# A projection chunk with its k tiles in another order, an output split beside it, and six heads' square roots taken together

**Profiler page.** The page is one execution under the profiler, slowest core; times in us unless marked ns, Lnnn a source line. Parts: engine busy times, 40 slices in busy tenths (PEclk is TensorE's granted clock), DMA queues, the critical chain, the costliest instruction groups (busy, mean ns, idle before and its releaser), DMA issues.

```text
span 3201.4 us, 37874 instructions
## 1 busy us (share of the span) xinstructions
PE 3158.3 (99%) x15119; PEld 2612.1 (82%) x15119; DVE 1874.1 (59%) x2085; ACT 1561.0 (49%) x2123; POOL 261.5 (8%) x329
## 2 busy tenths in 40 slices
PE   7999999999999999999999999999999999999999
PEld 6777788888888888878888888888888888888887
DVE  4667754555555668665554555567876445455445
ACT  5656543434444569554443434553455444444344
POOL 0000000000000011010820005830000000000000
PEclk9999999999999999999999999999999999999999
DMA  6444556566566565655656566766555666665664
GB/s 219 139 146 152 189 184 198 179 196 190 185 194 196 169 197 180 208 177 182 194 185 196 187 190 220 236 224 200 176 156 177 191 191 191 185 197 189 192 192 157
DMA packets 324784, 600.61 MB, mean 188 GB/s; under 512 B 33104, under 2 KB 40192, under 8 KB 324352
## 3 DMA queue, kind: packets, MB, share of 16 engines
q1 hardware_dynamic: 321728, 592.94, 59.4%
q10 hardware_dynamic: 2880, 5.24, 0.5%
HBM read 587.09 MB, written 11.01 MB: 187 GB/s over the span
## 4 chain that ended last, share of the span: by engine, by line
PE 94%; DVE 2%; ACT 1%; POOL 1%; DMA 1%; issue 1%; SPq 0%; ACTq 0%; POOLq 0%
PE pair L2004 29%; PE pair L2006 29%; PE pair L2005 29%; PE turn_ps L2035 2%; DVE lo L1234 1%; PE pair L2265 1%; PE pair L2371 0%; PE pair L2372 0%; DMA scratch_r<-rot_o 0%; PE misc_ps L2280 0%; ACT hi L624 0%; DVE xt_l L1502 0%; PE misc_ps L2294 0%; POOL b_pad L2609 0%; POOL rot_t L2473 0%
## 5 line engine op out<-in xcount | busy, mean ns | idle before, releaser
L1234 DVE TENSOR_TENSOR lo<-raw,hi 128x1024 fp32r<-128x1024 f32 x1084 | 1338.5, 1245 | 819.1 <-ACT hi L624 805.8
L624 ACT ACTIVATE hi<-raw 128x1024 fp32r<-128x1024 f32 x1084 | 1134.9, 1057 | 977.3 <-PE pair L2006 966.2
L2004 PE MATMUL pair<-hi,xt_h 128*128 128x512 f32 (+1 forms) x2784 | 1097.8, 394 | 15.4 <-DVE xt_l L1559 4.7
L2006 PE MATMUL pair<-lo,xt_h 128*128 128x512 f32 (+1 forms) x2784 | 1082.9, 389 | 0.0
L2005 PE MATMUL pair<-hi,xt_l 128*128 128x512 f32 (+1 forms) x2784 | 1081.8, 389 | 0.0
L2004 PEld LDWEIGHTS pair<-hi,xt_h 128*128 128x128 f32 x2784 | 523.8, 188 | 131.8 <-issue 15.1
L2006 PEld LDWEIGHTS pair<-lo,xt_h 128*128 128x128 f32 x2784 | 523.5, 188 | 109.8
L2005 PEld LDWEIGHTS pair<-hi,xt_l 128*128 128x128 f32 x2784 | 524.3, 188 | 102.9
L2004 PE MATMUL pair<-hi,ht_h 128*128 128x512 f32 x1504 | 587.2, 390 | 0.0
L2006 PE MATMUL pair<-lo,ht_h 128*128 128x512 f32 x1504 | 585.4, 389 | 0.0
L2005 PE MATMUL pair<-hi,ht_l 128*128 128x512 f32 x1504 | 585.1, 389 | 0.0
(11 more groups left out here) (310 smaller groups left out, 1581.3 us busy)
## 6 DMA issues: line engine op xcount, KB each, us to landing
raw<-in_mlp_w SPq DMA_DIRECT2D x512, 512.0 KB, 4.3
raw<-in_w_gate SPq DMA_DIRECT2D x88, 512.0 KB, 4.4
raw<-in_w_up SPq DMA_DIRECT2D x88, 512.0 KB, 4.2
raw<-in_w_down SPq DMA_DIRECT2D x88, 512.0 KB, 4.6
raw<-in_even_w_in SPq DMA_DIRECT2D x68, 512.0 KB, 3.9
raw<-in_odd_w_in SPq DMA_DIRECT2D x64, 512.0 KB, 4.0
raw<-in_w_in SPq DMA_DIRECT2D x64, 512.0 KB, 4.3
raw<-in_even_w_out SPq DMA_DIRECT2D x32, 512.0 KB, 3.9
```

What stands on the lines that cost most here:

```text
L624: nc.scalar.activation(hi[:, r], raw[:, slot], ACT.Copy).then_inc(sems["hi_ready"], 1)
L1234: nc.vector.tensor_tensor(lo[:, r], raw[:, slot], hi[:, r].bitcast(F32), ALU.subtract).then_inc(sems["lo_ready"], 1)
L2004: nc.tensor.matmul(to, xh[:, t0 + k, tok], h[:, k], start=s, stop=False)
L2006: mm = nc.tensor.matmul(to, xh[:, t0 + k, tok], l[:, k], start=False, stop=e)
```

**Starting point.**

| | before |
|---|---|
| median of 3 executions | 3204.62 us (3204.22 to 3204.67) |
| the profiled execution's own time | 3203.17 us |
| its span, first to last instruction | 3201.4 us |
| mean granted TensorE clock | 0.998 |
| TensorE busy | 3158.3 us (99%) |
| VectorE busy | 1874.1 us (59%) |
| ScalarE busy | 1561.0 us (49%) |
| chain of waits, share by TensorE | 94% |

**Computes.**

```python
def even_mixer(h, w_in, lq1, lk1, lq2, lk2, sub_g, sinks, w_out, lambda_init):
    proj = h @ w_in
    ...
    qa, ka, va, qs, ks, vs = jnp.split(proj, idx, axis=-1)
    a_out = diff_attention(
    ...
    b_out = swa_with_sinks(
    ...
    return jnp.concatenate([a_out, b_out], axis=-1) @ w_out

def diff_attention(q, k, v, lq1, lk1, lq2, lk2, sub_g, lambda_init):
    ...
        p = jax.nn.softmax(s, axis=-1).reshape(B, DIFF_HEADS, 2, Q_BLOCK, S)
        w = p[:, :, 0] - lam * p[:, :, 1]
        return jnp.einsum('bhqk,bkhe->bqhe', w.astype(v.dtype), v)
    ...
    o = rmsnorm(o, sub_g) * (1.0 - lambda_init)
```

**Change tried.** The last input projection chunk takes its units in the order 4 to 7, then 0 to 3. ScalarE and VectorE split the local heads' output in four pieces beside its units 4 to 7 (slots 64 to 67), where they did it in one go behind the chunk. The roots of heads 0 to 3 (slot 67) and 4 to 5 (slot 76) are taken together in slot 76, and scaled together in slot 77; the transposes of the two batches move from slots 68 and 77 to 78 and 80, their splits from 69 and 78 to 79 and 81. Heads 6 and 7 keep slots 84 to 86. The order given to the chunk also goes to the loads of its weights, and the calls with new signatures are left out below.

```diff
+        WINDOW_AT = 4
         BATCHES = ((0, 4, 0), (4, 6, 0), (6, 8, 2))
...
-        def batch_step(slot, after):
-            for b, (_, end, _) in enumerate(BATCHES):
-                k = 16 + 2 * end - 1
-                if FIRST + 2 * k + (k >= 24) + 5 + after == slot:
-                    return b
-            return None
-
-        def roots(b):
-            return stat[:, SUB:SUB + 16].rearrange("p (m h) -> p m h", m=M)[:, :, BATCHES[b][0]:BATCHES[b][1]]
+        ROOTED, NORMED = {76: (0, 0, 6), 84: (1, 6, 8)}, {77: (0, 0, 6), 85: (1, 6, 8)}
+        BATCH_TURN, BATCH_SPLIT = {78: 0, 80: 1, 85: 2}, {79: 0, 81: 1, 86: 2}
+
+        def roots(a, e):
+            return stat[:, SUB:SUB + 16].rearrange("p (m h) -> p m h", m=M)[:, :, a:e]
...
-                    k = each * j
+                    k = each * (order[j] if order else j)
...
+                        if order and j >= WINDOW_AT:
+                            self.split_window(j - WINDOW_AT)
...
-                b = batch_step(slot, 0)
-                if b is not None:
-                    self.eng.wait_ge(sems["a_out"], 16 + 2 * BATCHES[b][1])
-                    nc.scalar.activation(roots(b), roots(b), ACT.Sqrt, scale=1.0 / P, bias=eps_col
+                if slot in ROOTED:
+                    _, a, e = ROOTED[slot]
+                    self.eng.wait_ge(sems["a_out"], 16 + 2 * e)
+                    nc.scalar.activation(roots(a, e), roots(a, e), ACT.Sqrt, scale=1.0 / P, bias=eps_col
...
-                b = batch_step(slot, 2)
-                if b is not None:
-                    self.batch_hi(b)
+                if slot in BATCH_SPLIT:
+                    self.batch_hi(BATCH_SPLIT[slot])
...
-            def split_window(self):
-
-                self.eng.wait_ge(sems["unit_used"], self.T.at("pe"))
-                self.eng.wait_ge(sems["a_out"], 16)
-                for n in range(4):
-                    nc.scalar.activation(xt_h[:, 8 + 2 * n:10 + 2 * n], qk0[:, 16 + 2 * n:18 + 2 * n], ACT.Copy
-                                         ).then_inc(sems["w_hi"], 1)
+            def split_window(self, n):
+
+                self.eng.wait_ge(sems["unit_used"], self.T.at("pe") - 7 + n)
+                if n == 0:
+                    self.eng.wait_ge(sems["a_out"], 16)
+                nc.scalar.activation(xt_h[:, 8 + 2 * n:10 + 2 * n], qk0[:, 16 + 2 * n:18 + 2 * n], ACT.Copy
+                                     ).then_inc(sems["w_hi"], 1)
...
-                b = batch_step(slot, 1)
-                if b is not None:
-                    self.batch_norm(b)
+                if slot in NORMED:
+                    self.batch_norm(*NORMED[slot])
...
-                b = batch_step(slot, 2)
-                if b is not None:
-                    self.batch_lo(b)
+                if slot in BATCH_SPLIT:
+                    self.batch_lo(BATCH_SPLIT[slot])
...
-            def batch_norm(self, b):
-                a, e, _ = BATCHES[b]
+            def batch_norm(self, b, a, e):
+
                 self.eng.wait_ge(sems["o_root"], b + 1)
-                nc.vector.reciprocal(roots(b), roots(b)).then_inc(sems["dve_step"], 1)
+                nc.vector.reciprocal(roots(a, e), roots(a, e)).then_inc(sems["dve_step"], 1)
...
-            def split_window(self):
-
-                for n in range(4):
-                    t = 8 + 2 * n
-                    self.eng.wait_ge(sems["w_hi"], n + 1)
-                    nc.vector.tensor_tensor(xt_l[:, t:t + 2], qk0[:, 16 + 2 * n:18 + 2 * n],
-                                            xt_h[:, t:t + 2].bitcast(F32), ALU.subtract).then_inc(sems["w_lo"], 1)
+            def split_window(self, n):
+
+                t = 8 + 2 * n
+                self.eng.wait_ge(sems["w_hi"], n + 1)
+                nc.vector.tensor_tensor(xt_l[:, t:t + 2], qk0[:, 16 + 2 * n:18 + 2 * n],
+                                        xt_h[:, t:t + 2].bitcast(F32), ALU.subtract).then_inc(sems["w_lo"], 1)
...
-                            self.unit(x, ps, self.tile(x_tiles, width, j), j == 0, j == units - 1, width,
+                            self.unit(x, ps, self.tile(x_tiles, width, order[j] if order else j), j == 0, j == units - 1, width,
...
-                b = batch_step(slot, 1)
-                if b is not None:
-                    self.batch_turn(b)
+                if slot in BATCH_TURN:
+                    self.batch_turn(BATCH_TURN[slot])
...
-                self.eng.wait_ge(sems["o_normed"], b + 1)
+                self.eng.wait_ge(sems["o_normed"], (1, 1, 2)[b])
...
                 if c in (4, 5):
                     prev = e.chunk("tokens", w, x=XT, prev=prev, dst=v0[:, :, (c - 4) * CH:(c - 3) * CH], more=True,
+                                   order=(4, 5, 6, 7, 0, 1, 2, 3) if c == 5 else None,
                                    slot1=at)
...
-            e.split_window()
...
```

More of the change, by code:

```diff
@@ L406, in nothing @@
                 pass
-            setup = chunk = gates = s5_params = glu = final = mix_at = heads_at = prepare = split_window = nothing
+            setup = chunk = gates = s5_params = glu = final = mix_at = heads_at = prepare = nothing
             def turn_slot(self, prev, units, kind):
@@ L481, in unit, with chunk @@
                 self.T.add("unit")
-            def chunk(self, kind, w, units=8, width=CH, lead=None, slot=None, prep=None, **_):
+            def chunk(self, kind, w, units=8, width=CH, lead=None, slot=None, prep=None, order=None, **_):
                 src, t0, col0 = w
@@ L716, in chunk @@
                       more=False, final=False, gate=None, lru=None, constant=False, slot=None, slot1=None, prep=None, bank=0,
-                      stage=None, tail=False, parts=(), xlead=None, **_):
+                      stage=None, tail=False, parts=(), xlead=None, order=None, **_):
                 T, ps = self.T, pair[bank]
@@ L2041, in chunk @@
             def chunk(self, kind, w, x=None, units=8, width=CH, prev=None, lead=None, to=None, n=0, x_tiles=None,
-                      slot=None, slot1=None, prep=None, bank=0, ready=None, tail=False, final=False, parts=(), **_):
+                      slot=None, slot1=None, prep=None, bank=0, ready=None, tail=False, final=False, parts=(), order=None, **_):
                 T, ps = self.T, pair[bank]
```

**Effect.** New time over old: 0.9975, so close to no change.

The changed kernel took 3197.78 us (median of 16 executions, 3195.98 to 3199.63); the kernel before took 3204.77 us (16 executions, 3202.8 to 3211.05). The ratio is 0.9975, with a 95% interval from 0.9968 to 0.9982: 7.0 us less in the medians, 5.8 at the least by the interval. Note the spread too: 3.7 us after, 8.3 us before.

The account below looks back on a forecast made before the run. The prediction took TensorE to bound the kernel around the change. From 3204.6 us it took 3.2 for the join's stop and added 0.3 for head steps coming sooner, giving 3201.7 us, range 3200.0 to 3203.6.

Parts of the forecast that it names:

- The join loses its stop of 3.2 us: Between the last input projection chunk and the output projection, TensorE's stop goes: 3.2 us less.
- the sum: Whole kernel: 3204.6 - 3.2 + 0.3 = 3201.7 us, 0.09% less.
- The 0.3 us: At head steps that now come sooner than VectorE's probabilities: about 0.3 us taken off the gain.
- The 2.0 us stop stays: At the last heads' scaled output, TensorE's 2.0 us stop remains, as heads 6 and 7 keep root, scaling and transposes.
- The saved pair of table loads pays nothing by itself: On ScalarE, dropping one of three pairs of table loads frees 2.56 us off the path, with no gain by itself.
- The strongest way to slower: Six heads scaled in one go: TensorE waits 2.0 us for each of two transposes, small stop at the join; 3206 us.

Follow-up runs that it names:

- the first four variants: Split alone 3198.78 us, slots alone 3199.11, heads 0 to 3's transposes in slot 77 3202.48 (all against the changed kernel); middle batch one slot later, against kernel before, 3203.55.
- a stop of 4.77 us: Against the kernel before, VectorE waits for all four pieces of ScalarE's split of the local heads' output before taking its first; 3207.91 us, ratio 1.0005.

**Why the prediction was too careful.**

The main cause of the measured gain: the change removes two stops of TensorE, 3.2 us at the join of the two projections and 2.0 us before the transposes of heads 4 and 5. Counted by equal matmuls the stage takes 54.47 us before and 48.91 after, 5.56 us less. With the stops goes what they sometimes draw behind them, a granted clock of half: a second trace of the unchanged kernel took 58.62 us for the same stage.

- **The join loses its stop of 3.2 us: right, and a little small.** With the k order turned the split fits beside the chunk, and the first matmul of the output projection starts without a wait. 3.46 us went there, against 3.2 in the sum. The 0.3 us that the sum took off for head steps coming sooner show nowhere: no such wait stands in the trace of the changed kernel.
- **"The 2.0 us stop stays: the last two heads keep their root, scaling and transposes": wrong, and this is the step that failed.** The summary of waits names a line, and that line runs three times. The 2.0 us stood before the transposes of heads 4 and 5 (295.65 us), in the same slot as their scaling, and not before those of the last two heads (320.33 us, no wait). The change puts the transposes that need a scaling at least one group of units behind it, and the scaling of six heads ended 3 us before they came. With these transposes one slot later and nothing else changed, the stop went while all the table loads stayed; with the change whole but the transposes of heads 0 to 3 put right behind the scaling, a stop of 3.1 us came back and the kernel took 3202.48 us.
- **The saved pair of table loads pays nothing by itself: right for the second stop, not quite for the first.** With the batches' slots moved and the split left in one go behind the chunk, the join's stop fell from 3.21 to 1.90 us, because root and load no longer stood ahead of the split. In the whole change that is contained in the 3.46 us. Each load took 1.28 us in the traces. The Trainium skill, "ScalarE: Activation LUTs", section "What ACT_TABLE_LOAD costs", measures about 1283 ns for one, and the trace agrees.
- **The sum had no term for the clock: the second thing missing.** It was built on one profile of the kernel before (3203.17 us), in which the granted clock stayed full behind both stops. In a second one of the same program (3207.34 us) it was 0.66 from 256 to 266 us and 0.79 from 295 to 303, behind the same two stops; matmuls came every 0.43 us (the 1.2 GHz level) and not every 0.23 (2.4 GHz), and 2.54 and 1.61 us were lost. The changed kernel's trace has 1.00 in both stretches. The Trainium skill, "TensorE: Matmul & The Clock Gate", section "What's actually happening", has a gate that passes pulses by how busy the array has been recently, which fits a fall behind a stop. Its "Terms" put the penalty at the time spent throttled times the share of pulses withheld; an estimate by it for the second stretch is 8 us times 0.21, 1.7 us, and the trace agrees with 1.61. For the first the same estimate gives 7.3 us (258.7 to 266, behind the stop) times 0.37, 2.7 us, against 2.54 in the trace.
- **The strongest way to slower did not come.** That was a kernel of 3206 us, in which TensorE waits for the transposes behind the scaling of six heads. The scaling takes 1.82 us in one go, but TensorE waits for neither of the two groups of transposes behind it.

The account: 5.56 us between the traces of the stage, and up to 4.15 more in executions in which the clock would have fallen behind both stops, against 7.0 in the medians. The falls and their cost are shown in the traces; how often they come in this stage is not. Of eight traces, of the two kernels and of variants between them, four kept a stop of 3.2 us or more at the join, and three of these had a fall behind it; the four with a shorter stop or none had no fall there.

What is on record for every execution is the mean granted clock of its whole span, and it sides with the clock. In 32 executions of the kernel before, taken beside the first four variants, it averaged 0.9978, in the 16 of the changed kernel 0.9989. Of the 32, the nine at 0.999 averaged 3203.8 us and the three at 0.996 averaged 3208.8; the thirteen of the changed kernel at 0.999 averaged 3197.9, which is 5.8 us below the nine and close to the 5.56 of the stage. So it is likely that the last 1.4 us of the 7.0 are the clock's, though they were not measured apart, and they are also within the interval of the ratio, whose lower edge is 5.8 us.

Two things stay open. The halves of the change gained nearly as much as the whole: 6.3 us with the split alone, 6.0 with the batches' slots alone, though their stages shed 2.97 and 3.39. Their mean granted clocks were 0.9990 and 0.9987, and the three variants that kept a stop of 3.1 us or more had 0.9974 to 0.9976; this goes the right way, but how the times divide between the stage and the clock was not measured. And the variant with a stop of 3.1 us before the transposes has the low mean clock as well, while its trace shows no fall behind that stop but two elsewhere. The spread of the times decides nothing: it was 8.3 us for the kernel before and 3.7 for the changed one, but 2.3 and 3.5 for two variants that kept a long stop.

**What to carry to other kernels.**

A summary of waits sums by line; where a line runs once per batch, look up on the timeline which batch waited before saying whether a change touches it. A consumer placed right behind its producer's last step can stall the engine that sets the time (here one batch of three did); one group of its own work in between (here 3 us of slack) took that stop away, since the results were needed only later. And a short stop of TensorE can cost more than its length: take two traces of the kernel before, and compare them by the starts of equal matmuls, before putting one execution's idle time down as the price. Compare them over the whole span too, since differences elsewhere can add up to the one that is sought.

**What the runs showed of the hardware.**

A stop of 3.2 us was followed by a granted clock of half in two traces of three that had exactly this stop (2.8 and 2.5 us lost over the next 24 matmuls) and by none in the third; a stop of 4.77 us by a shorter fall (1.6 us lost). A stop of 2.0 us was followed by one in one trace of the kernel before (1.6 us) and by none in the other; two variants that kept it split in the same way. A stop of 3.1 us in the kernel with the transposes in slot 77 was followed by none, and one of 1.9 us at the join by none.

Shorter stops that all kernels have, far from this change, did the same. One of 2.3 to 2.9 us near 1400 us was followed by a fall in four traces of eight, and these four took about 1.5 us longer there, the stop itself taken off. One of 1.6 us near 2257 us was followed by a fall in one trace of eight (0.79 from 2255 to 2263 us), and one of 1.8 us near 2341 us in another one (0.79 from 2338 to 2346). Between the start and the end of the span no trace has a fall that does not stand behind a stop of 1.6 us or more.

The same instructions at the same distances thus take different times from execution to execution, and a stop can cost time behind it as well as its own length.
